# First stage with the own token tile unsplit, and layer 2's mixer with shorter fillers and x turned in a wait

## The diff under test

The own tile is no longer split for the first two chunks: its turned and gained rows go into a tile of their own, hn0, and are multiplied unsplit with the raw chunk. The order of the other tiles' products goes from product by product to pass by pass, so that hnL is read last. VectorE's and ScalarE's lists in the first stage are reordered, and `lo` of the first two chunks waits for the own tile's products; products on the identity into an unused bank stand ahead of and behind the first turn. `bias_rows` is fetched ahead of `mrow`. In layer 2's mixer, three fillers of 512 columns become two of 256, `own_turn(0)` goes ahead of the wait for the turned probabilities' copy, and one `hi` on ScalarE goes behind the normalisation.

```diff
@@
 AHEAD = 3
-KEEP_UP = 3
+WARM_UP = 11
+KEEP_WARM = 7
+KEEP_UP = 2
@@
         xqT = place("xqT", [P, XH, P], at=at_h2 + 6 * KB)
+        hn0 = place("hn0", [P, KT, P], at=at_f)
         qrow = place("qrow", [P, D], at=at_f)
@@
                              for t in (ps[:, 2 + 3 * (g % 2), 0:4 * OWN], xg[:, g % 2, 0:4 * OWN]))
-            to = hn1[:, 4 * (g % 2):4 * (g % 2) + 4, :] if g // 2 == MIX1 else xg[:, g % 2, :].rearrange("p (k t) -> p k t", t=P)
+            to = (hn0, hn1)[g // 2 == MIX1][:, 4 * (g % 2):4 * (g % 2) + 4, :] if g // 2 in (MAIN, MIX1) else xg[:, g % 2, :].rearrange("p (k t) -> p k t", t=P)
             return ps[:, 6 + g % 2, :].rearrange("p (k t) -> p k t", t=P), to
@@
                 if n == 4:
+                    sp.dma_start(bias_rows[:, :], rows_in[0:1, 0:2 * D].partition_broadcast(P)[:, 0, :]).then_inc(in_rows, 16)
                     sp.dma_start(mrow[:, :, :], mem.rearrange("t p d -> p t d")).then_inc(in_mem, 16)
-                    sp.dma_start(bias_rows[:, :], rows_in[0:1, 0:2 * D].partition_broadcast(P)[:, 0, :]).then_inc(in_rows, 16)
                 if n == FIRST["gu0"] + 4:
@@
             root(0)
+            norm_hi(0)
             hi(0)
-            norm_hi(0)
             square(1)
+            root(1)
             hi(1)
-            root(1)
             square(2)
+            norm_hi(1)
             root(2)
-            norm_hi(1)
             square(3)
@@
+            norm_hi(4)
+            norm_hi(5)
             act.wait_ge(lb_shift, 1)
             A(sm(LB, 0, NLB * NH), sm(LB, 0, NLB * NH), ACT.Exp).then_inc(lb_exp, 1)
-            norm_hi(4)
-            norm_hi(5)
             ahead(FIRST["i"] + 3)
@@
             A(xo1[:, :, 0:OWN], ps[:, 1, 0:XH * OWN].rearrange("p (h t) -> p h t", t=OWN), ACT.Copy).then_inc(xo_hi, 1)
-            hi(FIRST["out1"] + 3)
             act.wait_ge(ln_ms, 1)
@@
+            hi(FIRST["out1"] + 3)
             hi(FIRST["out1"] + 4)
@@
                 dve.wait_ge(hi_ready, i + 1)
+                if n == FIRST["i"]:
+                    dve.wait_ge(own_done, 1)
+                if n == FIRST["i"] + 1:
+                    dve.wait_ge(v_acc, 1)
                 V.tensor_tensor(lo_slots[SLOT[n]], raw_slots[SLOT[n]], wH[:, i % HI, :].bitcast(F32), ALU.subtract).then_inc(lo_ready, 1)
@@
                     dve.wait_ge(n_tr, g + 1)
-                    if g >= 2 and u != MIX1:
+                    if g >= 4 and u != MIX1:
                         dve.wait_ge(n_hi, split_before(u, half) - 1)
@@
-            V.memset(sm(ONE), 1.0).then_inc(one_set, 1)
-            mean(0)
-            scale(0)
-            dve.wait_ge(in_cst, 16)
-            norm_gain(0)
-            norm_lo(0, (0,))
-            lo(0)
-            norm_lo(0, (1,))
-            mean(1)
-            scale(1)
-            lo(1)
-            mean(2)
-            norm_gain(1)
-            scale(2)
-            norm_lo(1)
-            mean(3)
-            scale(3)
-            norm_gain(2)
-            norm_lo(2)
-            lo(2)
-            norm_gain(3)
-            norm_lo(3)
-            ahead(FIRST["i"])
-
             def value(half, t):
@@
-            for t in range(TILES):
+            V.memset(sm(ONE), 1.0).then_inc(one_set, 1)
+            mean(0)
+            scale(0)
+            dve.wait_ge(in_cst, 16)
+            norm_gain(0)
+            norm_lo(0)
+            mean(1)
+            scale(1)
+            lo(0)
+            norm_gain(1)
+            mean(2)
+            lo(1)
+            scale(2)
+            norm_lo(1)
+            mean(3)
+            norm_gain(2)
+            norm_lo(2)
+            scale(3)
+            norm_gain(3)
+            norm_lo(3)
+            lo(2)
+            value(0, 0)
+            ahead(FIRST["i"])
+
+            for t in range(1, TILES):
                 value(0, t)
@@
             ahead(FIRST["i"] + 2)
-            bounds()
             for t in range(TILES):
...
                     norm_lo(MEM0 + t)
+                if t == MT - 1:
+                    bounds()
             ahead(FIRST["i"] + 3)
@@
-            def first_rows(c):
+            def own_rows(c, first, last):
                 n = FIRST["i"] + c
-                ks = range(4 * c, 4 * c + 4)
-                pe.wait_ge(n_hi, c + 1)
-                pe.wait_ge(hi_ready, PLACE[n] + 1)
-                for k in ks:
-                    mm(ps[:, 0, :], hnH[:, 0, k, :], part(n, k % 4)[0], start=(k == 0), stop=False)
-                pe.wait_ge(n_lo, c + 1)
-                for k in ks:
-                    mm(ps[:, 0, :], hnL[:, 0, k, :], part(n, k % 4)[0], start=False, stop=False)
-                for k in ks:
-                    ready(n, k % 4)
-                    ins = mm(ps[:, 0, :], hnH[:, 0, k, :], part(n, k % 4)[1], start=False, stop=(k == KT - 1))
-                if c == 1:
+                pe.wait_ge(n_gain, c + 1)
+                pe.wait_ge(landed[SLOT[n]], 16)
+                for kk in range(first, last):
+                    k = 4 * c + kk
+                    ins = mm(ps[:, 0, :], hn0[:, k, :], raw_slots[SLOT[n]][:, kk * BLK:(kk + 1) * BLK], start=(k == 0), stop=(k == KT - 1))
+                if last == 4:
+                    ins.then_inc(v_acc if c else own_done, 1)
+
+            def prior_rows(t):
+
+                wide = lambda k: part(FIRST["i"] + k // 4, k % 4)
+                for k in range(KT):
+                    if k % 4 == 0:
+                        pe.wait_ge(n_hi, 2 * t + k // 4 + 1)
+                        pe.wait_ge(hi_ready, PLACE[FIRST["i"] + k // 4] + 1)
+                    mm(ps[:, t, :], hnH[:, t, k, :], wide(k)[0], start=(k == 0), stop=False)
+                for k in range(KT):
+                    if k % 4 == 0:
+                        pe.wait_ge(lo_ready, PLACE[FIRST["i"] + k // 4] + 1)
+                    mm(ps[:, t, :], hnH[:, t, k, :], wide(k)[1], start=False, stop=False)
+                if t < TILES - 1:
+                    turn(t + 1)
+                for k in range(KT):
+                    if k % 4 == 0:
+                        pe.wait_ge(n_lo, 2 * t + k // 4 + 1)
+                    ins = mm(ps[:, t, :], hnL[:, t, k, :], wide(k)[0], start=False, stop=(k == KT - 1))
+                    if t == TILES - 1 and k % 4 == 3:
+                        ins.then_inc(chunk_done, 1)
+                if t < TILES - 1:
                     ins.then_inc(v_acc, 1)
...
             pe.wait_ge(consts, 1)
+            def warm_up(times):
+
+                for i in range(times):
+                    mm(ps[:, 0, 0:P], ident[:, :], ident[:, :], start=True, stop=True)
+
+            warm_up(WARM_UP)
             turn(0)
-            first_rows(0)
+            warm_up(KEEP_WARM)
+            own_rows(0, 0, 4)
+            own_rows(1, 0, 2)
             turn(1)
-            first_rows(1)
-            turn(2)
+            own_rows(1, 2, 4)
             for t in range(1, TILES):
-                pe.wait_ge(n_lo, 2 * t + 2)
-                for c in range(2):
-                    value_rows(0, t, c)
-                if t < 2:
-                    turn(t + 2)
+                prior_rows(t)
             for t in range(TILES):
@@
                     for j in range(KEEP_UP):
-                        mm(ps[:, 1, :], ident[:, :], x[:, 0:BLK], start=True, stop=True)
+                        mm(ps[:, 1, 0:256], ident[:, :], x[:, 0:256], start=True, stop=True)
                     pe.wait_ge(s_norm, 2)
@@
             pe.wait_ge(kv_v, 2)
+            own_turn(0)
             pe.wait_ge(pt_copy, 2)
@@
             mm(ps[:, 4, OWN:P], sm(INV_D).broadcast_to([P, P]), ypart[:, :], start=True, stop=True).then_inc(ln_var, 1)
-            own_turn(0)
             pe.wait_ge(xo_hi, 2)
```

More of the change, by code:

```diff
@@ L304, in build @@
         dw_turned = sem("dw_turned")
+        own_done = sem("own_done")
         unit_hi, unit_lo = sem("unit_hi"), sem("unit_lo")
```

## The computation

```
def hgrn2_mixer(h, lb, onorm_g):
    q, fz, i, g = jnp.split(h, 4, axis=-1)
    ...
    v = i.astype(F32)
    ...

def conv_mixer(h, dw_w, dw_b, ln_g, ln_b):
    a, gate = jnp.split(h, 2, axis=-1)
    u = a * jax.nn.sigmoid(gate)
    y = depthwise_conv(u, dw_w) + dw_b        # 31 taps
    mu = jnp.mean(yf, axis=-1, keepdims=True)
    var = jnp.mean(jnp.square(yf - mu), axis=-1, keepdims=True)
    yn = (yf - mu) * lax.rsqrt(var + EPS) * ln_g + ln_b
    return jax.nn.silu(yn)

for layer in range(DEPTH):
    hn = rmsnorm(x, norm_mix_g[layer])
    proj = hn @ a_w_in[j] + a_b_in[j]         # layer 2: b_w_in, b_b_in
    kv = mem_n @ xattn_w_kv[layer]
    x_out = cross_attn(xq, kv[..., :X_WIDTH], kv[..., X_WIDTH:])
    x = x + jnp.concatenate([m_out, x_out], axis=-1) @ w_out[layer]
    hn = rmsnorm(x, norm_ffn_g[layer])
    gu = hn @ ffn_w_gu[layer]
    x = x + (silu(gu[..., :FFN_HIDDEN]) * gu[..., FFN_HIDDEN:]) @ ffn_w_down[layer]
return rmsnorm(x, final_norm_g)
```

## Where the time went without the edit

| | us |
|---|---|
| median of 3 runs | 486.23 (486.02 to 487.54) |
| the profiled execution: time, and span of its slowest core | 487.15, 485.6 |
| spans of the eight cores | 481.8 to 485.6 |
| PE busy, share of the span | 457.0 (94%) |
| DVE busy | 368.9 (76%) |
| ACT busy | 318.6 (66%) |
| DMA moved | 126.20 MB, mean 260 GB/s |

### Its profile

One profiled execution on the slowest core, in us unless ns is written; L12 is line 12 of the kernel. 1 busy time (PEld: TensorE's weight loads), 2 busy tenths in 40 slices (PEclk: granted clock), 3 DMA queues, 4 the chain that ended last, 5 costly groups with the idle time before them and its releaser, 6 DMA issues.

```text
span 485.6 us, 6772 instructions; the slowest of 8 cores (481.8 to 485.6 us)
## 1 busy us (share of the span) xinstructions
PE 457.0 (94%) x2232; PEld 361.8 (75%) x2232; DVE 368.9 (76%) x370; ACT 318.6 (66%) x414; POOL 22.2 (5%) x36
## 2 busy tenths in 40 slices
PE   1699999999999999999999999999999989999974
PEld 1588888888899899888788888875466558777652
DVE  2779655755586687867899998676796988999883
ACT  2655358632434447838977776666997859998572
POOL 0006200000000000000000000000330000000001
PEclk9999999999999999999999999999999999999998
DMA  7999169520089853699999999999999999999921
GB/s 204 326 316 332 51 179 313 201 88 0 0 248 327 294 173 95 175 271 340 337 343 337 336 345 340 326 337 345 340 329 339 343 333 327 335 284 341 335 86 23
DMA packets 17954, 126.20 MB, mean 260 GB/s; under 512 B 1984, under 2 KB 2112, under 8 KB 3072
## 3 DMA queue, kind: packets, MB, share of 16 engines
q1 hardware_dynamic: 17920, 125.76, 78.9%
HBM read 125.49 MB, written 0.26 MB: 259 GB/s over the span
## 4 chain that ended last, share of the span: by engine, by line
PE 71%; DMA 9%; ACT 8%; DVE 5%; issue 5%; SPq 1%; ACTq 0%; DVEq 0%
PE ps L1322 18%; PE ps L1324 17%; PE ps L1323 17%; DMA raw_more<-weights 7%; PE ps L1636 6%; ACT wH L538 5%; DMA raw<-weights 3%; PE ps L1475 2%; DVE wL L890 2%; DVE lo_more L890 1%; PE ps L1431 1%; PE ps L1342 1%; SPq L438 1%; PE ps L1328 1%; PE ps L1329 1%
## 5 line engine op out<-in xcount | busy, mean ns | idle before, releaser
L890 DVE TENSOR_TENSOR wL<-raw,wH 128x2048 fp32r<-128x2048 f32 x68 | 154.8, 2288 | 19.4 <-ACT wH L538 14.5
L538 ACT ACTIVATE wH<-raw 128x2048 fp32r<-128x2048 f32 x68 | 129.9, 1916 | 29.8 <-PE ps L1324 14.6
L890 DVE TENSOR_TENSOR lo_more<-raw_more,wH 128x2048 fp32r<-128x2048 f32 x34 | 77.5, 2286 | 7.2 <-ACT wH L538 7.2
L538 ACT ACTIVATE wH<-raw_more 128x2048 fp32r<-128x2048 f32 x34 | 64.9, 1914 | 4.6 <-PE ps L1324 2.4
L1322 PE MATMUL ps<-wH,hnH 128*128 128x512 f32 x96 | 38.4, 400 | 0.1
L1323 PE MATMUL ps<-wH,hnL 128*128 128x512 f32 x96 | 37.4, 390 | 0.0
L1322 PE MATMUL ps<-wH,hfH 128*128 128x512 f32 x88 | 35.4, 403 | 0.3 <-DVE lo_more L890 0.3
L1328 PE MATMUL ps<-wH,hf 128*128 128x512 f32 x84 | 34.3, 408 | 1.0 <-DVE wL L890 0.5
L1323 PE MATMUL ps<-wH,hfL 128*128 128x512 f32 x88 | 34.4, 391 | 0.0
L1324 PE MATMUL ps<-wL,hnH 128*128 128x512 f32 x80 | 31.2, 390 | 0.0
L1322 PE MATMUL ps<-hnH,wH 128*128 128x512 f32 x64 | 25.6, 400 | 0.0
(11 more groups left out here) (298 smaller groups left out, 988.7 us busy)
## 6 DMA issues: line engine op xcount, KB each, us to landing
raw<-weights SPq DMA_DIRECT2D x78, 1024.0 KB, 17.1
raw_more<-weights SPq DMA_DIRECT2D x36, 1024.0 KB, 17.8
bias_rows<-rows SPq DMA_DIRECT2D x2, 1024.0 KB, 17.6
xrow<-xw SPq DMA_DIRECT2D x3, 512.0 KB, 14.8
mrow<-mem SPq DMA_DIRECT2D x1, 1024.0 KB, 25.3
x<-xw SPq DMA_DIRECT2D x1, 512.0 KB, 4.7
fin_row<-rows SPq DMA_DIRECT2D x1, 512.0 KB, 24.9
out<-res SPq DMA_DIRECT2D x1, 256.0 KB, 3.0
```

What stands on the lines that cost most here:

```text
L538: A(wH[:, i % HI, :], raw_slots[SLOT[n]], ACT.Copy).then_inc(hi_ready, 1)
L890: V.tensor_tensor(lo_slots[SLOT[n]], raw_slots[SLOT[n]], wH[:, i % HI, :].bitcast(F32), ALU.subtract).then_inc(lo_ready, 1)
```

## Measured

Change in run time: -0.68%.

| | median of the kernel before | median of the changed kernel | ratio, 95% interval |
|---|---|---|---|
| first comparison (8 runs each) | 486.29 | 484.08 | 0.9932 [0.9911, 0.9953] |
| second comparison (chip 11; 15 and 7 runs) | 485.16 | 499.76 | 0.9892 [0.9874, 0.9910] |

In many executions some cores ran at a granted clock near 0.935 and ended some 20 us later (three of eight of the changed kernel in the first comparison, five of seven in the second); the ratios leave those executions out. By the ratios the change gives 3.3 us in the first comparison and 5.2 us in the second.

A forecast was written before the change was run, and what follows sets the result against it. TensorE was taken to bound the kernel until about 206 us, then TensorE and the DMA, both full, to 460. 486.2 less 3.2 (first stage) and 1.0 (layer 2's mixer) gave 482.0 us, range 480.0 to 484.8.

The forecast's parts named there:

- The first stage, 3.2 us forecast: First stage: own products and turns fill the wait after the landing at 16.45; three tiles end at 39.6, before 42.8.
- The mixer, some 1.5 us by the fillers and up to 0.9 by the rounding put off: Layer 2's mixer: fillers fall from 2.79 to about 0.9 us; the 1.90 us rounding no longer precedes the square root.
- only what the stream lacks can be collected: Layer 2's mixer, under a full DMA stream: 327 against 340 GB/s over 385 to 460 leaves at most 3 us; 1.0 counted.
- The weight stream starts that much earlier: After about 206 us: time saved in the first stage, 3.2 us, lets the later stretch's weight stream start earlier.
- The slower side: First stage: own products at half pace, each tile waiting 2 us for VectorE, give 488 us; slower by over 0.3%: chance 0.04.

## Afterwards

### Why the prediction came out right, and where it did not

The time came as predicted: 482.0 us were forecast, and the ratio of 0.9932 makes 483.0 of 486.3. Part of that is luck: the 1.0 us that was counted for the mixer stands between the 2.0 us that it gives on TensorE and the loss to late landings, which the forecast did not have. The size of the mixer on TensorE was somewhat high, and one step, on what sets the end, failed.

The cause of the gain: TensorE does its work 5.1 us earlier. The issue of its last two weight chunks begins at 429.5 in place of 434.6 us, mean of eight cores. With the first stage alone the spans of cores at full clock fell by 2.8 us, with the mixer alone by 1.2, and with both, the fetch of the final gain left out before and after so that no landing was late, by 4.9.

**The first stage, 3.2 us forecast.** Right in size and in its path. Two own products behind the landing at 16.45, the turn, two more; tile 1 from 20.70 (forecast 21.1), the second half of v at 39.3 (forecast 39.6). It started at 42.5 before: 3.2 us. Until 206 us nothing gave it back: the bias rows of layer 2 were issued 2.9 us earlier on seven of the eight cores.

The saving needs each tile to read its remainder hnL last, at least with the changed lists of VectorE and ScalarE. With the three products of a tile side by side again, and the rest of the first stage left as changed, the kernel was 3.3 us slower than before the change: tile 1 then waited 4.55 us for hnL, and the clock fell to 0.50 behind the wait. So the unsplit own tile does not save by itself there; it keeps TensorE at work over a time in which the split operands are not ready. Those lists put hnL of tile 1 behind the remainders of both chunks on VectorE, so a list made for products side by side might wait less: that was not tried. Nor was the pass order with a split own tile, nor were the products on the identity or the order of the two fetches by themselves.

**The mixer, some 1.5 us by the fillers and up to 0.9 by the rounding put off.** Somewhat high. From the issue of layer 2's bias rows to the first product of the output projection it is 168.1 to 168.4 us on all sixteen cores of the changed kernel and of the one with the mixer alone, and 170.1 to 170.5 on six of the eight before: 2.0 us less in the mean. The normalisation gained only 0.4 beyond that: its square root starts 0.7 us behind that first product (369.66 and 370.38), 1.1 before (374.82 and 375.90). What the forecast left out is the clock. With the old mixer the granted clock is 0.50 over 373.5 to 380 us on one core of the profiled execution. In the second comparison 27 of 120 cores of the kernel before had a mean clock of 0.990 or less and ended 2.7 us later than those at full clock; with the new mixer 1 core in 172 had. What in the old mixer brings the clock down, no run separates.

**The step that failed: "only what the stream lacks can be collected", at most 3 us by 327 against 340 GB/s, and 1.0 counted.** It took the full DMA as what bounds the end, and the missing GB/s as the measure of it. In the second comparison the stream does not bound the kernel before: without the fetch of the final gain, which frees the stream, it took the same time (0.9997, interval 0.9985 to 1.0010). And 4.3 us of added fillers in the changed kernel's mixer cost 4.2 us up to the last issue, although the DMA was busy throughout. The lower GB/s was not missing transfers either: from 424 to 436 us the DMA share is 0.99 at 282 GB/s, and 1.00 at 335 once that fetch is gone. In the first comparison's profiled execution the stream did end seven of eight cores, before the change too, but by a late last landing, which 327 against 340 GB/s does not show: over 385 to 460 us both kernels moved 327.

What holds in its place: a core ends 46.9 us after the issue of its last two weight chunks begins (46.8 to 47.0 on every core of the kernels without the gain fetch and of the one with the first stage alone), or, where the last chunk lands late, 15.2 us after that landing. The change pulls the chain forward by 5.1 us and uncovers the landings. In the first comparison the cores ended 3.5 us behind their chain in the mean, before the change 1.6; the difference, 1.9 us, is what is missing from 5.1 to the 3.2 that the spans show. On the core that ended last, most of it arose before the last chunk was issued: the issue ahead of it took 6.05 us in place of 4.29.

In the second comparison the same kernel gave 5.2 us; of its two profiled cores at a clock above 0.99 neither had a late landing, and its cores at full clock ended at 476.1 us in the mean, 4.6 us under the kernel before. The rest fits the low clock of the old mixer, which no longer holds up the slowest core. So the 1.0 us counted for the mixer is not its worth: the whole measured gain in the first comparison is about that of the first stage, as much as the mixer gave on TensorE having been lost to late landings there. Alone, in the kernel before, the mixer gave 1.2 us.

**"The weight stream starts that much earlier."** True (2.9 us). Where no landing was late, it was TensorE's chain and not the stream that brought the end forward.

**The slower side** (VectorE's two remainders ahead of the gains, a pause and half pace) did not come: no gap of TensorE from 18.3 to 39.3 us. The half pace exists, and the run with the products side by side shows it.

### What to carry to other kernels

Where two resources are both full, busy shares do not tell which sets the end; load or relieve each in turn, and look at the last landing of every core. Here 4.3 us added to TensorE cost 4.2 and 0.5 MB taken from the stream of the kernel before gave 0.1, while in another comparison late landings ended most cores and took 1.9 us of the gain. Where an operand is split for precision, put the product that needs the part which is ready last at the end of the accumulation, and fill the time before it with something that needs no split. Compare cores at the same granted clock, and then count those at a lower one, since the kernel's time is that of the worst of eight.

### What the runs showed of the hardware

- A late tail of the stream. With the same work, and the last pair of issues begun at 428.44 on core 1 and 429.03 on core 7, the last chunk was there before it was needed on the one, and landed at 467.25, 8 us after core 1 was at that point, on the other. There the issue ahead of the last chunk took 6.05 us in place of 0.33, and at the end one to three tenths of the DMA engines were at work over some 5 us. Every profiled core that ended over 0.5 us behind its chain had the issue ahead of its last chunk held up like that (0.53 to 6.05 us); on the others it took 0.40 us at most. The Trainium skill (DMA: Bandwidth & Descriptors, "Why a DMA increments its semaphore by 16 and not by 1") says that a DMA's engines finish independently and that only the full count means that all data has landed. The tail agrees with it. Why some engines lag, and more in one comparison than in another, no run shows.
- A fetch of one 4 KB row into 128 partitions (0.5 MB) lowers the stream from 335 to 282 GB/s over 12 us at nearly the same DMA share (1.00 and 0.99).
- The granted clock can be low after short pauses. In the changed kernel it is 0.59 in the mean from 8.60 to 12.80, behind a pause of 2.28 us, although 4.57 us of products on the identity stood ahead of the pause, and 1.00 from 12.80, when the own tile's products start.
- It can also be low with hardly a pause. In the kernel before it is 0.50 over 373.5 to 380 us on core 4 and 1.00 on core 3, and the longest wait of TensorE that core 4's timeline shows from 363 us on is 0.57 us, in a stretch with many products of 64 columns.
- The recorded clock is not always the pace. In the kernel before, from 13.9 to 17.3 us, the clock is recorded as 1.00 and eight products of 512 columns come 0.40 us apart in the mean (14.07 to 17.30), and 0.23 later.
